# PSUM-resident tanh/silu, joined bf16 transposes, one bias matmul per bank and column-wise weight pieces in an eight-core HGRN2 / gMLP step

## The chip, the cores and the metric

One Trainium2 chip, eight cores, one program on all of them. Each core takes one prompt of 2048 tokens and 16 decode sequences of 4 tokens (64 sample rows); nothing is exchanged between cores. The metric is device microseconds of the slowest core. On a core, TensorE (PE) multiplies, VectorE (DVE), ScalarE (ACT) and GpSimd (POOL) do the element work, and SyncE (SP) only issues transfers. POOL also issues every transfer that converts float32 to bfloat16 on the way.

## The reference, cut to what matters

```python
# layer 0 (HGRN2), per head of 128
q = silu(x @ Wq); log_f = log(lb + (1 - lb) * sigmoid(x @ Wf)); v = x @ Wi; gate = x @ Wg
cum = cumsum(log_f) within a chunk; q_dec = q * exp(cum); k_inv = (1 - f) * exp(-cum)
o = causal(q_dec k_inv^T) v + q_dec S;  S = exp(cum_last) * S + k_end^T v
o = o * rsqrt(mean(o^2) + eps) * gnorm * silu(gate);  x = LN(ALPHA * x + o @ w_out_a)
# layer 1 (chunked gMLP, chunks of 128 positions, 16 groups of 128 channels)
u, v = gelu(x @ Wu), layer_norm(gelu(x @ Wv));  z = x @ Wz
mixed[t, g] = sum_s tril(W_s[g])[t, s] v[s, g] + b_s[g, t]
x = LN(ALPHA * x + (u * mixed * silu(z)) @ w_out_b)
```

Outputs are x after both layers, the HGRN2 states and the normalised v rows of the samples.

## The kernel before

The prompt is worked in two halves of 1024 tokens (`for sbi in range(2)`). A half goes through five stages.

1. **Layer 0**: for each of 16 heads two *units* (`l0_prompt`, 512 tokens each, `bi` 0 and 1). A unit projects four times: `proj(1)` (forget), `proj(0)` (query), `proj(3)` (gate), each 8 matmuls of 512 columns (row name `PS<-XT,WH 128x512`), and v, 32 matmuls of 128 columns (`PS<-WH,XT`). ACT makes tanh, silu and silu out of the three banks, into tiles `tz`, `tq`, `tg` in SBUF (L585, L587, L589), and `lf` by Ln (L590). DVE scans `lf` into `C` (L613, L615), ACT takes exponentials (L619, L620), then come `Bb` = (tz+1)·lf on DVE (L624) and `Ab` = tq·C on POOL (L622). PE transposes `Bb` with `identB`, makes scores from `Bb` and `Ab` (`PS<-ARENA 128x64`, `64x64`), and the state update (`PS<-ARENA 128x128`); DVE chains the states (L651, L656) and writes the outgoing one (L663). PE makes the output (`PS<-SCO,ARENA`), and `l0_out` normalises it with one matmul by ones (`PS<-ARENA,onesB`). Eight heads of each half (0 to 7 in the first, 8 to 15 in the second) also have a *sample* part (`l0_sample`), with 64 columns (`XTS`), its own `Bb` on DVE (L696) and its 2048-wide state work (L704, L721 on DVE, L711 on ACT, L723 on POOL). I call such a head a sample head.
2. **First output projection** (`outproj_ln`): per tile of 128 rows 2 x 16 matmuls by `WBIG` (holding `woa`), LayerNorm on DVE, then `transposes` of the float32 result `X1` by `identF` into `XT`, in two banks of four.
3. **uz, first eight groups** (`uz`), then the **v tiles** (`v_tile`, `WBIG` holding `wv`): gelu, LayerNorm over 2048, mixing matmuls `PS<-WST,ARENA` with, for every group, one bias matmul of two rows (`PS<-RR,LL`).
4. **uz, second eight groups**, while `WBIG` is reloaded with `wob`.
5. **Second output projection**; in the first half of the prompt, `x_tile` loads and transposes the next 1024 tokens beside it.

Nothing in the code fixes the order on the engines. Every operation is recorded with a cost and a priority; `Plan.schedule` sorts them by its own clock into one in-order stream per engine, with eight PSUM banks to hand out, and `Plan.emit` writes them with their semaphore waits. An operation marked `port` is kept apart from POOL's in that clock; `early` moves a transfer forward. A bank asked for by a projection (`front`) is given only while more than `RESERVE` = 3 banks are idle, unless it is the next in the recorded order. In layer 0 the tiles `tz`, `tq`, `lf`, `C` have two copies, `A`, `B`, `V`, `tg` three.

Every transfer is issued from L147, every matmul from L318 (the transposes of whole tiles from L545). `lbc` holds the constants of the forget gate: two small loads, the second recorded behind the first, then four DVE operations and one Ln (L528); no Ln of a unit (L590) can run before that.

## Time and profile before

| | |
|---|---|
| median of 3 runs | 1588.03 us (1545.05 to 1633.83) |
| profiled execution | 1545.5 us |
| its span on the slowest core | 1544.4 us (other cores 1519.1 to 1537.5) |
| busy: PE, DVE, ACT, POOL | 1360.9, 988.1, 780.3, 610.2 us |
| mean granted TensorE clock, all cores | 0.926 to 0.935 |

The profiled execution lies 0.5 us above the lowest of the three runs and 2.7% below their median. Busy times are of one core. A busy PE is not PE at its peak, since ends of matmuls are modelled; the start of one row to the start of the next is the safer measure, and is used below.

### The profile page before, as it was taken

Reading aid. Unit: us, or ns where it says so; the run is one execution under the profiler, and the core shown is the slowest. Engines: PE = TensorE matmul, PEld = TensorE weight load, DVE = VectorE, ACT = ScalarE, POOL = GpSimd, SP = SyncE. Lnnn points to the kernel's source line nnn. Section 1 sums busy time; section 2 is a strip of 40 time slices with the busy share of each in tenths; the row PEclk is TensorE's granted clock in tenths of the full one; section 3 lists DMA queues with packets and bytes.
Section 4 is the critical chain, followed back from the end, with each engine's and each line's share of the span. In section 5 each row is a group of like instructions: output and inputs, shape, how many; then the busy total and the mean of one; then the engine's idle time right before and its main releaser. Section 6 shows DMA issues by size and latency. Waiting matters only on the chain.

```text
span 1544.4 us, 25656 instructions; the slowest of 8 cores (1519.1 to 1544.4 us)
## 1 busy us (share of the span) xinstructions
PE 1360.9 (88%) x9798; PEld 755.0 (49%) x9798; DVE 988.1 (64%) x1905; ACT 780.3 (51%) x1423; POOL 610.2 (40%) x696
## 2 busy tenths in 40 slices
PE   6778888888979979999999898888888997998997
PEld 3445454555535434544455555555553553444443
DVE  1566857666767415863767777676777742586467
ACT  1656776776841324533157787676673132444410
POOL 2244755434430314563014554554543042476400
PEclk9788798999979989999999999879887998998999
DMA  8466765533322662095344444445343175216212
GB/s 198 102 131 106 154 129 103 115 55 56 56 55 69 98 107 42 1 186 114 120 127 73 86 86 86 98 116 136 84 114 111 62 113 94 54 25 118 50 42 75
DMA packets 42631, 144.69 MB, mean 94 GB/s; under 512 B 5392, under 2 KB 7440, under 8 KB 42512
## 3 DMA queue, kind: packets, MB, share of 16 engines
q0 software_dynamic: 21296, 76.70, 30.3%
...
## 4 chain that ended last, share of the span: by engine, by line
PE 50%; DVE 21%; ACT 14%; DMA 8%; POOL 4%; issue 2%; SPq 0%; DVEq 0%; POOLq 0%; ACTq 0%
PE PS L318 49%; DMA WBIG<-wv 4%; DVE ARENA L613 4%; DVE ARENA L815 3%; DVE ARENA L615 2%; DMA WH<-wuz 2%; DVE ARENA L624 2%; DVE ARENA L656 2%; PE PS L545 2%; ACT ARENA L675 2%; ACT ARENA L590 1%; ACT ARENA L676 1%; DVE ARENA L677 1%; ACT L675 1%; DMA ARENA<-xp 1%
## 5 line engine op out<-in xcount | busy, mean ns | idle before, releaser
L318 PE MATMUL PS<-XT,WH 128*128 128x512 bf16 x2560 | 601.7, 389 | 5.7 <-ACT ARENA L585 1.9
L318 PEld LDWEIGHTS PS<-XT,WH 128*128 128x128 bf16 x2560 | 248.1, 100 | 293.7 <-issue 36.0
L318 PE MATMUL PS<-WBIG,OT 128*128 128x512 bf16 x1024 | 229.5, 384 | 2.3 <-issue 1.3
L318 PEld LDWEIGHTS PS<-WBIG,OT 128*128 128x128 bf16 x1024 | 100.6, 99 | 124.0 <-issue 11.0
L318 PE MATMUL PS<-ARENA 128*128 128x128 bf16 (+5 forms) x1360 | 127.0, 224 | 31.9 <-DVE ARENA L703 7.8
L318 PE MATMUL PS<-WH,XT 128*128 128x128 bf16 x2048 | 135.1, 228 | 0.0
L318 PE MATMUL PS<-WBIG,XT 128*128 128x512 bf16 x512 | 119.6, 391 | 17.6 <-DMA WBIG<-wv 17.3
L318 PEld LDWEIGHTS PS<-WH,XT 128*128 128x128 bf16 x2048 | 127.9, 103 | 7.1 <-issue 1.0
L679 POOL TENSOR_TENSOR OT<-ARENA 128x512 bf16<-128x512 f32 x64 | 84.6, 1322 | 115.2 <-DVE ARENA L677 115.2
L743 DVE BATCH_NORM_STATS2 ARENA<-ARENA 128x6 f32<-128x512 f32 (+1 forms) x136 | 93.8, 690 | 51.7 <-ACT ARENA L811 47.5
L786 DVE SCALAR_TENSOR_TENSOR ARENA<-ARENA,PS 128x512 f32<-128x512 f32 (+1 forms) x80 | 46.2, 592 | 115.6 <-ACT ARENA L785 115.5
L598 DVE CAST ARENA<-PS 128x512 bf16<-128x512 f32 (+1 forms) x80 | 48.1, 602 | 106.6 <-PE PS L318 106.4
L318 PEld LDWEIGHTS PS<-ARENA 128*128 128x128 bf16 (+2 forms) x1360 | 82.8, 107 | 66.2 <-issue 51.8
L817 POOL TENSOR_TENSOR ARENA<-ARENA,GB 128x512 bf16<-128x512 f32 (+1 forms) x68 | 85.2, 1284 | 45.3 <-DVE ARENA L815 45.3
L613 DVE TENSOR_TENSOR_SCAN ARENA<-scm,ARENA 128x64 f32<-128x64 f32 x256 | 90.4, 412 | 14.2 <-ACT ARENA L590 14.0
L617 POOL TENSOR_TENSOR ARENA<-ARENA 128x4 f32<-128x4 f32 x64 | 18.3, 286 | 200.3 <-DVE ARENA L615 199.1
L622 POOL TENSOR_TENSOR ARENA<-ARENA 128x512 bf16<-128x512 f32 x64 | 81.7, 1278 | 36.1 <-ACT ARENA L620 34.1
L318 PEld LDWEIGHTS PS<-WBIG,XT 128*128 128x128 bf16 x512 | 49.4, 100 | 80.0 <-issue 25.6
L677 DVE SCALAR_TENSOR_TENSOR ARENA<-PS,gnc,ARENA 128x512 f32<-128x512 f32 (+1 forms) x80 | 51.5, 650 | 53.8 <-ACT ARENA L676 53.5
L815 DVE TENSOR_SCALAR ARENA<-ARENA 128x512 f32<-128x512 f32 (+1 forms) x68 | 78.8, 1228 | 7.6 <-ACT ARENA L747 7.6
L659 POOL TENSOR_TENSOR ARENA<-ARENA 128x384 bf16<-128x384 f32 x64 | 65.7, 1027 | 44.3 <-DVE ARENA L656 44.0
L318 PE MATMUL PS<-identB,ARENA 128*128 128x128 bf16 (+1 forms) x272 | 32.1, 242 | 57.6 <-DVE ARENA L624 48.2
(145 smaller groups left out, 2108.9 us busy)
## 6 DMA issues: line engine op xcount, KB each, us to landing
...
WBIG<-wv POOLq DMA_DIRECT2D x16, 512.0 KB, 24.9
...
```

The lines of the kernel that those rows point to most:

```text
L318: return lambda t: t.matmul(out(), lhsT=lhsT, rhs=rhs, start=start, stop=stop, skip_group_check=True)
L598: V(lambda v, b=b: v.tensor_copy(out=Vt[0:rows, 0:ntile * 128], in_=b.v(ntile * 128, rows)), (b,), (Vt,), c_dve(ntile * 128))
L613: S.rec("dve", [lambda v, n=n: v.tensor_tensor_scan(out=Dm[:, n, 65:129], data0=scm[:, 1:65], data1=L3[:, n, 64:128], initial=0.0, op0=ALU ...
L622: P(lambda e: e.tensor_tensor(out=Ab[:].rearrange("p (c t) -> p c t", t=128), in0=tq[:].rearrange("p (c t) -> p c t", t=128), in1=Dt, op=A ...
L659: P(lambda e: e.tensor_tensor(out=T3[:, n0:4, :], in0=Pst[:, n0:4, :], in1=G[:, n0:4].rearrange("p (c o) -> p c o", o=1).to_broadcast([128 ...
L675: A(lambda a: a.activation(out=rs[:, 0:N], in_=b.v(N), func=AF.Ln, scale=1.0 / 128.0, bias=epsc), (b, lbc), (rs,), c_act(N), "ln")
L677: V(lambda v: v.scalar_tensor_tensor(out=rs[:, 0:N], in0=bo.v(N), scalar=gnc[:, h:h + 1], in1=rs[:, 0:N], op0=ALU.mult, op1=ALU.mult), (bo ...
L679: P(lambda e: e.tensor_tensor(out=ot, in0=rs[:, 0:N], in1=tg[:, 0:N], op=ALU.mult), (rs, tg), otb, c_pool(N))
L743: V(lambda v, c=c, ap=ap: v.bn_stats(out=st[0:rows, c * 6:(c + 1) * 6], in_=ap), (pb,), (st,), 0.69)
L786: V(lambda v: v.scalar_tensor_tensor(out=T3[:, 0:N], in0=T3[:, 0:N], scalar=1.0, in1=bk[1].v(N), op0=ALU.add, op1=ALU.mult), (T3, bk[1]), ...
L815: V(lambda v, nb=nb: v.tensor_scalar(out=vg[nb][0:rows, :], in0=vg[nb][0:rows, :], scalar1=st[0:rows, 24:25], scalar2=st[0:rows, 26:27], o ...
L817: P(lambda e, nb=nb: e.tensor_tensor(out=ng[nb][0:rows, :], in0=vg[nb][0:rows, :], in1=GB[0:rows, nb * 512:(nb + 1) * 512], op=ALU.mult), ...
```

## The change

- **tanh and silu stay in PSUM.** `tz` and `tq` are no longer tiles: ACT writes them back into the bank of their projection, and `Bb` and `Ab` read them there. Both are now on DVE (POOL is not given PSUM operands). The outgoing state (L663) moves from DVE to POOL. The room in SBUF goes to a third copy of `lf` and `C`.
- **Transposes in bf16, one bank.** All eight 128x128 transposes of a tile go into one bank as bf16, by `identB`. `X1` is first copied to bf16 by ACT (`X1B`); the input tiles arrive in bf16, so `x_tile` loads go from SP's queue to POOL's.
- **Bias.** A bank of the mixing holds four groups; its four bias matmuls of 2 rows x 128 columns become one of 5 rows x 512 columns (9 rows for the samples). `LL` holds the four row vectors and a row of ones, `RR` a block diagonal of column sums and the bias row; both are prepared in layer 0, with `LNG` used as the mask, so `lnload(0)` moves from head 2 to head 4.
- **Big weights by output columns.** A piece of `WBIG` now holds 512 output columns: a v bank (`nb`) needs two pieces in place of all eight, half an output projection four.
- Planner marks: the two 1024-wide LayerNorm operations and the last product of uz are marked `port`, two costs differ.

```diff
-        for nm in ("tz", "tq", "lf"):
-            f32(nm, 0)
+        f32("lf", 0)
...
+        f32("lf", 2)
+        F["C", 2] = c0v.get("C2", [128, 520], F32)
...
+        XST = [c4v.get("XST%d" % k, [128, 1024], BF16) for k in range(4)]
...
-            S.dma("sp", stg[0:rows, 0:1024], src, stg, True, rows * 4096, early=400)
+            S.dma("pool", stg[0:rows, :].rearrange("p (a b) -> p a b", b=512), src.rearrange("p (a b) -> p a b", b=512), stg, True, rows * 4096, early=400)
...
+            b = bank(True)
+            bb = lambda: b.v().bitcast(BF16)
+            T([lambda t, kc=kc: t.transpose(bb()[:, kc * 128:kc * 128 + rows], stg[0:rows, kc * 128:(kc + 1) * 128], identB[0:rows, 0:rows])
+               for kc in range(8)], (stg, identB), (b,), 0.48)
...
+            if src is wv:
+                part = src[:, :].rearrange("p (k c) -> p k c", c=2048)[:, (k % 2) * 4:(k % 2) * 4 + 4, (k // 2) * 512:(k // 2 + 1) * 512]
+            else:
+                part = src[:, :].rearrange("p (e f) -> p e f", f=1024)[:, (k % 4) * 4:(k % 4) * 4 + 4, (k // 4) * 512:(k // 4 + 1) * 512]
...
-            b = proj(1)
-            A(lambda a, b=b: a.activation(out=tz[:, 0:N], in_=b.v(N), func=AF.Tanh, scale=-0.5), (b,), (tz,), c_act(N), "tanh")
+            tz = proj(1)
+            A(lambda a: a.activation(out=tz.v(N), in_=tz.v(N), func=AF.Tanh, scale=-0.5), (tz,), (tz,), c_act(N), "tanh")
...
-            P(lambda e: e.tensor_tensor(out=Ab[:].rearrange("p (c t) -> p c t", t=128), in0=tq[:].rearrange("p (c t) -> p c t", t=128), in1=Dt, op=ALU.mult),
-              (tq, C), (Ab,), c_pool(512))
-            V(lambda v: v.scalar_tensor_tensor(out=Bb[:], in0=tz[:], scalar=1.0, in1=lf[:], op0=ALU.add, op1=ALU.mult),
-              (tz, lf), (Bb,), 0.66, port=True)
+            V(lambda v: v.scalar_tensor_tensor(out=Bb[:], in0=tz.v(), scalar=1.0, in1=lf[:], op0=ALU.add, op1=ALU.mult),
+              (tz, lf), (Bb,), c_dve(512))
+            V(lambda e: e.tensor_tensor(out=Ab[:].rearrange("p (c t) -> p c t", t=128), in0=tq.v().rearrange("p (c t) -> p c t", t=128), in1=Dt, op=ALU.mult),
+              (tq, C), (Ab,), c_dve(512))
...
-            V(lambda e: e.tensor_scalar(out=sout, in0=Pst[:, 4, :], scalar1=C[:, 516:517], scalar2=None, op0=ALU.mult), (Pst, C), (sbuf2,), 0.25, port=True)
+            P(lambda e: e.tensor_scalar(out=sout, in0=Pst[:, 4, :], scalar1=C[:, 516:517], scalar2=None, op0=ALU.mult), (Pst, C), (sbuf2,), 0.6)
...
-                T([MM(lambda b=b: b.v(512, rows), xt[:, kc, :], wb_raw[:, kc, nb * 512:(nb + 1) * 512], kc == 0, kc == 7) for kc in range(8)],
-                  (xb, *WBIG), (b,), 8 * c_mm(512))
+                T([MM(lambda b=b: b.v(512, rows), xt[:, kc, :], wb_raw[:, nb * 2 + kc // 4, (kc % 4) * 512:(kc % 4) * 512 + 512], kc == 0, kc == 7) for kc in range(8)],
+                  (xb, *WBIG[nb * 2:nb * 2 + 2]), (b,), 8 * c_mm(512))
...
-                  [MM(lambda b=b, g=g: b.v(tw, 128, (g % gpb) * tw), LL[(g // 8) * 64:(g // 8) * 64 + 2, (g % 8) * 128:(g % 8 + 1) * 128],
-                      Rs[(g // 8) * 64:(g // 8) * 64 + 2, (g % 8) * tw:(g % 8 + 1) * tw], False, True) for g in gs],
+                  [MM(lambda b=b: b.v(), Ls, Rj, False, True)],
...
+                xbt = X1B[n % 2]
+                A(lambda a, ti=ti, rows=rows, xbt=xbt: a.activation(out=xbt[0:rows, :], in_=X1[ti][0:rows, :], func=AF.Copy), (X1[ti],), (xbt,), c_act(1024))
+                transposes(ti, xbt, 1)
```

Since the planner sorts the whole program, the streams differ nearly everywhere. Two places on PE and one on SP are shown.

PE in layer 0 of the second half, inside one sample head, before: `XT,WH` are projections, `identB` the transpose of `Bb`, `ARENA 128x64` and `64x64` the scores, `ARENA 128x128` the state update, `SCO` the output.

```order
L318 MATMUL PS<-XT,WH 128x512 x24
L318 MATMUL PS<-SCO,ARENA 128x128 x4
L318 MATMUL PS<-ARENA 128x128 x4
L318 MATMUL PS<-WH,XT 128x128 x32
L318 MATMUL PS<-ARENA,onesB 128x512
L318 MATMUL PS<-XT,WH 128x512 x24
L318 MATMUL PS<-identB,ARENA 128x128 x4
L318 MATMUL PS<-ARENA 128x64 x4
L318 MATMUL PS<-ARENA 64x64 x4
L318 MATMUL PS<-ARENA 128x128 x4
```

The same place after.

```order
L318 MATMUL PS<-XT,WH 128x512 x8
L318 MATMUL PS<-identB,ARENA 128x128 x4
L318 MATMUL PS<-XT,WH 128x512 x8
L318 MATMUL PS<-ARENA 128x64 x4
L318 MATMUL PS<-ARENA 64x64 x4
L318 MATMUL PS<-ARENA 128x128 x4
L318 MATMUL PS<-XT,WH 128x512 x8
L318 MATMUL PS<-WH,XT 128x128 x32
L318 MATMUL PS<-SCO,ARENA 128x128 x4
```

The three projections that stood in one block are spread: one stands between the transpose of `Bb` and the scores, one before the output.

PE at the start of the v tiles, first half, before (`XT,WH x8` is half a uz step here, `WBIG,XT x8` one v bank).

```order
L318 MATMUL PS<-XT,WH 128x512 x24
L545 MATMUL PS<-identF,ARENA 128x128 x8
L318 MATMUL PS<-XT,WH 128x512 x104
L318 MATMUL PS<-WBIG,XT 128x512 x48
L318 MATMUL PS<-XT,WH 128x512 x128
```

After.

```order
L318 MATMUL PS<-XT,WH 128x512 x32
L549 MATMUL PS<-identB,ARENA 128x128 x8
L318 MATMUL PS<-XT,WH 128x512 x96
L318 MATMUL PS<-WBIG,XT 128x512 x88
L318 MATMUL PS<-XT,WH 128x512 x128
```

The same 128 uz matmuls stand ahead of the first v bank; behind it come eleven v banks in place of six.

SP's queue at the start of the program, before.

```order
L147 DMA ARENA<-xp 128x1024 x4
L147 DMA lbc<-lbl 128x16
L147 DMA gnc<-gnm 128x16
L147 DMA LNG<-lng 128x1024
L147 DMA LNB<-lnb 128x1024
L147 DMA ARENA<-xs 64x1024
L147 DMA ARENA<-xp 128x1024 x3
L147 DMA lbc<-lbl 128x16
```

After.

```order
L147 DMA ARENA<-s 128x1024 x2
L147 DMA lbc<-lbl 128x16
L147 DMA gnc<-gnm 128x16
L147 DMA LNB<-lnb 128x1024
L147 DMA lbc<-lbl 128x16
```

The input tiles are gone from it (they head POOL's queue, before the first head's weights), two loads of sample states stand in front, and the second `lbc` load has moved up.

## Rows read from the trace of the kernel before

**Rows 1.** Busy time by stage: stretch, its length, then PE, PEld, DVE, ACT, POOL, clock.
```profile
60.70:275.00 214.30, 180.31 (x1549) 106.63 (x1550) 142.39 (x322) 146.07 (x272) 109.95 (x140) 0.85 0.64 123
275.00:449.40 174.40, 143.55 (x1270) 89.91 (x1269) 126.94 (x310) 125.89 (x206) 77.73 (x90) 0.92 0.36 69
551.60:655.00 103.40, 102.67 (x583) 49.61 (x584) 61.85 (x83) 45.81 (x79) 43.89 (x38) 0.97 0.21 37
777.00:945.00 168.00, 155.97 (x1385) 95.72 (x1383) 118.55 (x295) 127.76 (x204) 72.15 (x91) 1.00 0.45 91
945.00:1168.00 223.00, 182.63 (x1659) 116.36 (x1657) 163.72 (x363) 152.79 (x294) 113.15 (x120) 0.84 0.44 107
```

**Rows 2.** The same view: one sample head, and eight units without samples.
```profile
1067.30:1095.94 28.64, 24.47 (x221) 15.92 (x220) 20.24 (x46) 19.18 (x37) 14.82 (x16) 0.86 0.43 114
853.48:929.74 76.26, 69.73 (x652) 43.73 (x650) 56.84 (x145) 61.10 (x99) 39.01 (x49) 1.00 0.47 87
```

**Rows 3.** Waits of PE, 40 to 440 us, the longest: total, times, longest one.
```profile
PE PS L318 <- DVE ARENA L624: 29.9, 16, 5.1
```

**Rows 4.** Groups by line and shape: busy us, mean ns of one, idle before.
```profile
L622 POOL TENSOR_TENSOR ARENA<-ARENA 128x512 bf16<-128x512 f32 x64 | 81.7, 1278 | 36.1 <-ACT ARENA L620 34.1 <-ACT ARENA L621 1.5
L624 DVE SCALAR_TENSOR_TENSOR ARENA<-ARENA 128x512 bf16<-128x512 f32 x64 | 59.3, 927 | 8.9 <-ACT ARENA L619 8.5
L786 DVE SCALAR_TENSOR_TENSOR ARENA<-ARENA,PS 128x512 f32<-128x512 f32 x64 | 43.9, 687 | 112.7 <-ACT ARENA L785 112.7
L663 DVE TENSOR_SCALAR SC<-ARENA 128x128 f32<-128x128 f32 x32 | 27.9, 871 | 0.9
L663 DVE TENSOR_SCALAR ARENA<-ARENA 128x128 f32<-128x128 f32 x32 | 18.7, 585 | 1.1
L654 POOL TENSOR_SCALAR ARENA<-SC,ARENA 128x128 bf16<-128x128 f32 x16 | 10.4, 648 | 0.0
```

**Rows 5.** Timeline of PE in that sample head: start, us, operation.
```profile
1077.28 1.95 PE L318 MATMUL PS<-WH,XT 128*128 128x128 bf16 x32
...
1093.34 3.29 PE L318 MATMUL PS<-WH,XT 128*128 128x128 bf16 x32
```

**Rows 6.** Timeline of the start of the program, by engine.
```profile
22.63 7.87 PE L318 MATMUL PS<-XT,WH 128*128 128x512 bf16 x24 [1.12 <-DVE XT L554]
...
23.56 0.33 SPq L147 DMA_DIRECT2D lbc<-lbl  x1
...
45.12 1.28 ACT L528 ACT_TABLE_LOAD   x1
...
50.71 0.58 PE L318 MATMUL PS<-identB,ARENA 128*128 128x128 bf16 x4 [5.11 <-DVE ARENA L624]
```

**Rows 7.** Timeline of PE, second half: a float32 tile transpose and what follows.
```profile
1243.09 1.04 PE L545 MATMUL PS<-identF,ARENA 128*128 128x128 f32 x8
1243.96 3.62 PE L318 MATMUL PS<-XT,WH 128*128 128x512 bf16 x16
```

**Rows 8.** Timeline of PE: bias matmuls in a v tile, and 512-column matmuls.
```profile
668.36 0.39 PE L318 MATMUL PS<-RR,LL 2*128 2x128 bf16 x4
668.69 0.40 PE L318 MATMUL PS<-WST,ARENA 128*128 128x128 bf16 x4
...
1431.46 7.07 PE L318 MATMUL PS<-XT,WH 128*128 128x512 bf16 x32
1438.37 0.63 PE L318 MATMUL PS<-XTS,WH 128*128 128x64 bf16 x16
```

**Rows 9.** Timeline of PE at the first v bank of each half; landing of the first eight wv pieces.
```profile
551.63 8.55 PE L318 MATMUL PS<-WBIG,XT 128*128 128x512 bf16 x27 [9.36 <-DMA WBIG<-wv]
...
1282.42 7.95 PE L318 MATMUL PS<-WBIG,XT 128*128 128x512 bf16 x25 [7.93 <-DMA WBIG<-wv]
...
DMA to landing us min/median/max: 6.9/24.9/34.0
```

**Rows 10.** Timeline of PE: uz weights behind the wob pieces, first half.
```profile
694.62 7.07 PE L318 MATMUL PS<-XT,WH 128*128 128x512 bf16 x32 [0.78 <-DMA WH<-wuz]
```

122 lines of the change are left out of this document (68 added, 54 removed).

## The prediction

> **What bounds the kernel now.** I read the busy table by stage first, because the share over the whole span (PE 88%) hides two kinds of stage. From 551.6 to 655 us PE is busy 102.67 of 103.40 us: the gMLP stages are PE's, and only less PE work or a hole filled shortens them. Layer 0 is different [rows 1]: its four stretches take 214.3, 174.4, 168.0 and 223.0 us and leave PE idle for 34.0, 30.9, 12.0 and 40.4 us, 117 us together. No engine is full there; the worst of the others, DVE in the last stretch, is busy 163.72 of 223.00. So the layer is bound by the chain through the engines and by how the fixed order spaces it. A sample head takes 28.64 us with PE busy 24.47 at a granted clock of 0.86, while eight units without samples take 76.26 us (9.53 each) at 1.00 [rows 2]. The low clock adds: 32 matmuls of 128 columns take 1.95 us in one place of that head and 3.29 in another [rows 5]. What PE waits for first by name is `Bb`: 29.9 us in 16 waits [rows 3]. Last I read the timeline at the seams, where PE stands still for transfers: 9.36 and 7.93 us for `wv` [rows 9].
>
> **The change, part by part.** Each term is made against the profiled execution, 1545.5 us (span 1544.4 and 1.1 around it).
>
> *Layer 0.* `Ab` leaves POOL, where one took 1278 ns. The nearest row for a DVE operation with one PSUM operand of that size is L786, 687 ns; I take it for both `Ab` and `Bb`, so `Bb` falls from 927 ns by 240. The outgoing state leaves DVE, (871+585)/2 = 728 ns [rows 4]. Per unit DVE does 687 - 240 - 728 = -281 ns, 18 us less over 64 units. POOL loses 1278 ns and gains the state, whose nearest row is its own 128-wide L654, 648 ns: -630 a unit. The path from the exponentials to the scores was 1278 ns on POOL after the second exponential; it is now 687 after it, or 2 x 687 after the first. Some 0.5 us of latency goes. A sum of latencies is no time, though: PE's idle time has to be filled, and the order shows with what. Where three projections stood in a block and the transpose, scores and output followed bare, one projection now stands between each pair. It costs PE 8 x 0.216 = 1.73 us (32 matmuls start 6.91 us apart [rows 8]), as long as the mean wait for `Bb`, 29.9/16 = 1.87. I therefore count on half of PE's idle time in the two stretches with sample heads, (34.0 + 40.4)/2 = **-37 us**, and on a quarter in the other two, where the blocks were already split, (30.9 + 12.0)/4 = **-11 us**. The ends: all 117 us at best; at worst nothing, or a loss, which is a rival below. ACT writing into PSUM has no row; its reads from PSUM and SBUF are both in use, I take no difference.
>
> On ports a rule bears: the mean of L624 is 927 ns against 687 for L786, though both pass 512 elements; the first has two SBUF operands and POOL at work beside it [rows 4]. The Trainium skill (GPSIMD Engine Reference, Key points) says that POOL shares its SBUF interfaces with VectorE and contends with DVE operations with two SBUF inputs. The trace agrees as far as these two rows go; by the rule the scans would gain a little too, which I leave out.
>
> *Start.* The first transpose of `Bb` runs at 50.71 us, having waited 5.11; before it the Ln of the gate constants needs the second `lbc` load, issued only at 23.56, and its table is loaded at 45.12 [rows 6]. SP's queue no longer carries the input tiles, so `lbc` stands behind 1 MB in place of 2, and the second load need not wait for three more tiles. Input tiles and weights share POOL's queue, so the first projection (22.63) stays within some 3 us. On the other side, ACT and DVE reach the `lbc` operations earlier in their order, and would block on them if it came late. Between +3 and -20 I take **-8 us**.
>
> *Transposes.* Eight float32 ones take 0.87 us from start to start [rows 7]; eight bf16 of 128 columns 8 x 1.95/32 = 0.49 [rows 5]. That is 0.38 us on 17 tiles of `X1` and 8 input tiles beside the second projection, all in PE-bound stages: **-9 us**. The copy to bf16 on ACT is hidden behind the next tile's 32 matmuls (6.91 us), since ACT is nearly idle there; only its latency at the last tile counts, and 96 uz matmuls cover it.
>
> *Bias.* Four of 128 columns take 0.33 us, one of 512 takes 0.216 [rows 8]: 0.114 x 64 = 7.3 us. The v tiles also keep DVE and POOL busy in turn, so some of it becomes waiting. Between 0 and -7 I take **-4 us**.
>
> *wv by columns.* Now 9.36 + 7.93 us idle, and then slow matmuls: 27 in 8.55 us and 25 in 7.95 where 0.216 each would be 5.8 and 5.4 [rows 9]. Together 22.5 us. The pieces land from 6.9 to 34.0 us after their issue, one after the other, so the first two are there long before PE asks, at 542.3. The last two are asked for with the fourth bank, three banks (5.2 us) later, so up to 4.2 and 2.7 us of wait stay: 22.5 - 6.9 = 15.6 at least if the clock stays up. Between -9 and -22 I take **-17 us**.
>
> *Queue.* POOL's queue now carries input tiles between the `wob` pieces and the uz weights, on which PE already waits 0.78 us [rows 10]. Two tiles ahead of the first weights; a piece takes (34.0 - 6.9)/7 = 3.9 us and a tile is half of one: **+3 us**, 0 to 8.
>
> Sum: -37 - 11 - 8 - 9 - 4 - 17 + 3 = -83, so 1545.5 - 83 = **1462 us**. That is 5.4% below the profiled execution and 8% below the median of the three runs, which is itself 2.7% above the profiled one.
>
> **Rivals.**
>
> *Layer 0 gives nothing* (the chain, not the spacing, is the limit, and DVE's order takes up what POOL lost). For it: DVE is busy 20.24 of 28.64 us in a sample head and waits in order. Then only the rest counts: -8 - 9 - 4 - 17 + 3 = -35, **1510 us**.
>
> *Layer 0 gives all.* PE's holes close, and its clock rises with them, as in the stretch at 1.00: -35 - 117 = -152, **1393 us**. Against it: even that best stretch has 12.0 us idle.
>
> *Slower: banks.* `tz` and `tq` hold two of eight banks from the projection through Ln, scan and exponentials to `Bb` and `Ab`, up to a unit's own time (28.64/2 = 14 us), where each was free after one ACT operation. If a projection then finds no bank, PE waits where it now has filler. The price of such a wait is the present one for `Bb`, 1.87 us: on the 32 units of sample heads, where the state work wants banks as well, +60 - 35 gives 1570 us; on all 64 units +120 - 35 gives **1630 us**. It decides from 35/64 = 0.55 us a unit. Against it: the planner knows the eight banks and found an order with the projections spread; for it: that order holds only if DVE keeps the planned times. The Trainium skill (ScalarE: Activation LUTs, Step-by-step) calls PSUM the lower-latency destination for ScalarE, with the caveat that this helps only if TensorE doesn't need most of PSUM. No row shows a ScalarE write to PSUM; the caveat is this rival.
>
> **Chances.** Forecast (1425 to 1500) 0.58; layer 0 nothing 0.20; all 0.09; banks 0.08; the change's terms mostly cancelled, about 1540, 0.05. A measurement of this kernel tells 2% (31 us) from no change, so below 1514.6 is faster: the first, the third and 0.6 of the second, 0.79. Slower, above 1576, is the upper part of the banks case, 0.07. The rest, 0.14, is within 2%. The range goes from the middle between forecast and best case, with the other terms at their good ends, 1405, to layer 0 without gain and start and queue at their bad ends, 1525.
>
> **What would show it.** In the trace after, a sample head should take 26 to 27 us with PE's idle time near 2 us; waits of PE for `Bb` under 1 us each; DVE's `Ab` and `Bb` near 690 ns. At the v tiles no wait for `wv` over 4 us and no slow matmuls behind it. Tile transposes 0.5 us, the first transpose of `Bb` near 40 us. I am wrong if projections in layer 0 wait for DVE (a bank), if `Ab` in PSUM takes clearly over 0.7 us, or if the `lbc` operations block ACT at the start.

## The result, and the profile after

The changed kernel takes 1498.23 us (median of four runs, 1495.74 to 1506.17) beside 1566.54 us for the kernel before in the same session. The ratio of the comparable runs is 0.972, 95% interval 0.967 to 0.978: 2.8% or some 43 us faster. Forecast were 83. The direction was right and the size was not. In some executions one die ran at a lower clock; such runs are left out of all comparisons, and such a die (of e4 and e5) out of the table of stages.

The page of the changed kernel begins so:

```profile
span 1505.1 us, 25226 instructions; the slowest of 8 cores (1479.1 to 1505.1 us)
...
PE 1338.7 (89%) x9592; PEld 715.4 (48%) x9592; DVE 931.3 (62%) x1930; ACT 832.1 (55%) x1468; POOL 573.2 (38%) x709
```

ScalarE rose from 780.3 to 832.1 us. Most of that is table loads (`ACT_TABLE_LOAD`, between functions that do not share a table): 140 of 1283 ns instead of 106, 43.6 of the 51.8 us. Busy time by stage, to be laid beside [rows 1], then one sample head [rows 2]:

```profile
54.40:255.00 200.60, 167.44 (x1536) 100.51 (x1536) 138.33 (x327) 153.60 (x269) 99.81 (x136) 0.91 0.61 130
255.00:423.00 168.00, 145.48 (x1326) 89.39 (x1326) 116.48 (x308) 135.47 (x221) 67.24 (x91) 0.99 0.43 72
744.50:905.00 160.50, 143.63 (x1258) 87.14 (x1255) 101.93 (x274) 120.57 (x191) 59.15 (x86) 0.97 0.45 83
905.00:1138.40 233.40, 196.00 (x1803) 117.37 (x1804) 166.34 (x396) 177.22 (x320) 98.51 (x120) 0.90 0.46 107
...
1067.00:1095.00 28.00, 23.16 (x221) 13.96 (x220) 21.86 (x54) 22.50 (x40) 11.61 (x14) 0.94 0.46 118
```

In the first half PE's idle time falls from 64.9 us (34.0 + 30.9) to 55.7. In the second it is 54.3 where it was 52.4. Over all four stretches the idle time fell by 7.3 us, from 117.2 to 109.9, and PE's busy time by 9.9, at a better clock in three of them. The head says it in small: it leaves PE idle for 28.00 - 23.16 = 4.8 us, where [rows 2] have 28.64 - 24.47 = 4.2. All that the head gained is busy time of PE, 24.47 to 23.16 us, with the granted clock at 0.94 where it was 0.86. The groups that answer to [rows 4]:

```profile
L593 ACT ACTIVATE ARENA<-PS,lbc 128x512 f32<-128x512 f32 x64 | 49.2, 771 | 0.4
L628 DVE TENSOR_TENSOR ARENA<-PS,ARENA 128x512 bf16<-128x512 f32 x64 | 43.9, 688 | 8.7 <-ACT ARENA L624 7.7 <-ACT PS L590 0.5
L626 DVE SCALAR_TENSOR_TENSOR ARENA<-PS,ARENA 128x512 bf16<-128x512 f32 x64 | 43.7, 683 | 24.0 <-ACT ARENA L623 23.4
L667 POOL TENSOR_SCALAR ARENA<-ARENA 128x128 f32<-128x128 f32 x32 | 19.9, 621 | 0.1
```

The prices were forecast well (687 for `Ab` and `Bb`, 648 for the state). So the miss is not in them. VectorE's scans fell too, from 412 to 343 ns each, some 18 us over 256 of them; the prediction named that and left it out. Where PE waits in the first layer 0, beside [rows 3], and then the wait of the scan over the whole program, which was 14.0 us (L613 for L590) before:

```profile
PE PS L318 <- DVE ARENA L626: 17.6, 12, 3.5
PE PS L318 <- ACT ARENA L676: 10.8, 16, 0.9
PE PS L318 <- ACT ARENA L679: 4.0, 5, 1.9
...
DVE ARENA L617 <- ACT ARENA L593: 54.4, 26, 4.6
```

The wait for `Bb` fell from 29.9 to 17.6 us, but two on ScalarE's share of the head norm (the squares, L676, and the Ln of their sum, L679) grew from 7.2 and 2.6 us in the same window to 10.8 and 4.0, and VectorE's scan now stands behind ScalarE's Ln (L593). From 40 to 1140 us the two norm waits went from 8.9 and 5.9 us to 20.1 and 12.2, and the one for `Bb` from 44.5 to 33.7. Most of the wait for L679 is one of projections, over the whole program, before and then after:

```profile
L318 PE MATMUL PS<-XT,WH 128*128 128x512 bf16 x2560 | 601.7, 389 | 5.7 <-ACT ARENA L585 1.9 <-DVE XT L554 1.1 <-ACT ARENA L675 0.9
```
```profile
L318 PE MATMUL PS<-XT,WH 128*128 128x512 bf16 x2560 | 619.3, 396 | 20.5 <-ACT ARENA L679 10.3 <-DMA WH<-wia 5.7 <-DVE ARENA L652 1.2
```

A projection reads nothing that L679 writes; what it can wait for there is the PSUM bank that L679 frees when it has read the norm sum. So part of the banks rival did come: in layer 0 the projections' own idle time went from 3.8 to 14.6 us.

PE's timeline at the places of [rows 6, 7, 9]: the first projection, the first transpose of `Bb`, a tile's eight transposes and what follows, then the last v bank that waits in each half.

```profile
24.66 7.89 PE L318 MATMUL PS<-XT,WH 128*128 128x512 bf16 x24 [5.66 <-DMA WH<-wia]
...
45.39 0.58 PE L318 MATMUL PS<-identB,ARENA 128*128 128x128 bf16 x4
...
520.27 17.39 PE L318 MATMUL PS<-WBIG,XT 128*128 128x512 bf16 x72 [3.45 <-DMA WBIG<-wv]
...
729.36 0.61 PE L549 MATMUL PS<-identB,ARENA 128*128 128x128 bf16 x8
729.81 1.46 PE L318 MATMUL PS<-WBIG,OT 128*128 128x512 bf16 x6
...
1246.16 13.31 PE L318 MATMUL PS<-WBIG,XT 128*128 128x512 bf16 x48 [7.05 <-DMA WBIG<-wv]
```

The first transpose of `Bb` came 5.3 us earlier, though the first projection came 2.0 us later: with the input tiles ahead of them in POOL's queue, the first head's weights (`wia`) are now waited for, 4.8 to 6.3 us on the eight cores, where no core waited for them before. A transposed tile takes 0.45 us in place of 0.87. But `wv` is still waited for: 3.45 us in the first half, and 0.83 + 7.05 in the second, which had 7.93.

### The profile page after: what moved, and what is told of

Same layout as the page of the kernel before. It is cut to its first block, busy times and chain, and to the rows that moved or that the text cites. A ratio compares the mean times of both kernels' runs of the same rounds, so it can differ in the third digit from the quotient of the medians.

```text
span 1505.1 us, 25226 instructions; the slowest of 8 cores (1479.1 to 1505.1 us)
## 1 busy us (share of the span) xinstructions
PE 1338.7 (89%) x9592; PEld 715.4 (48%) x9592; DVE 931.3 (62%) x1930; ACT 832.1 (55%) x1468; POOL 573.2 (38%) x709
## 3 DMA queue, kind: packets, MB, share of 16 engines
q0 software_dynamic: 42304, 81.03, 35.6%
## 4 chain that ended last, share of the span: by engine, by line
PE 56%; ACT 17%; DVE 13%; DMA 6%; POOL 5%; issue 2%; ACTq 0%; POOLq 0%; DVEq 0%
PE PS L318 56%; DMA WBIG<-wv 5%; ACT L593 2%; DVE ARENA L617 2%; DVE ARENA L619 2%; POOL ARENA L821 2%; ACT ARENA L676 2%; ACT ARENA L593 2%; DMA WH<-wia 1%; DVE ARENA L819 1%; ACT ARENA L679 1%; ACT ARENA L623 1%; ACT ARENA L592 1%; DVE ARENA L626 1%; DVE ARENA L660 1%
## 5 line engine op out<-in xcount | busy, mean ns | idle before, releaser
L318 PE MATMUL PS<-XT,WH 128*128 128x512 bf16 x2560 | 619.3, 396 | 20.5 <-ACT ARENA L679 10.3
L318 PEld LDWEIGHTS PS<-WBIG,OT 128*128 128x128 bf16 x1024 | 99.5, 98 | 120.1 <-issue 5.2
L318 PE MATMUL PS<-ARENA 128*128 128x128 bf16 (+4 forms) x1360 | 116.4, 213 | 22.8 <-DVE ARENA L628 5.7
L318 PE MATMUL PS<-WH,XT 128*128 128x128 bf16 x2048 | 129.2, 223 | 0.0
L318 PEld LDWEIGHTS PS<-WH,XT 128*128 128x128 bf16 x2048 | 122.2, 100 | 7.6 <-issue 0.7
L683 POOL TENSOR_TENSOR OT<-ARENA 128x512 bf16<-128x512 f32 x64 | 81.7, 1277 | 97.2 <-DVE ARENA L681 96.9
L663 POOL TENSOR_TENSOR ARENA<-ARENA 128x384 bf16<-128x384 f32 (+1 forms) x64 | 63.2, 988 | 139.9 <-DVE ARENA L660 139.4
L617 DVE TENSOR_TENSOR_SCAN ARENA<-scm,ARENA 128x64 f32<-128x64 f32 x256 | 72.3, 343 | 54.6 <-ACT ARENA L593 54.4
L318 PEld LDWEIGHTS PS<-ARENA 128*128 128x128 bf16 (+2 forms) x1360 | 76.8, 102 | 59.0 <-issue 43.7
L318 PEld LDWEIGHTS PS<-WBIG,XT 128*128 128x128 bf16 x512 | 50.2, 101 | 78.9 <-issue 28.0
L815 ACT ACTIVATE ARENA<-PS 128x512 f32<-128x512 f32 (+1 forms) x68 | 40.3, 596 | 78.8 <-PE PS L318 66.1
L750 ACT ACTIVATE ARENA<-ARENA,lbc 128x1 f32<-128x1 f32 (+1 forms) x51 | 14.8, 292 | 122.5 <-DVE ARENA L749 116.0
L788 ACT ACTIVATE ARENA<-PS 128x512 f32<-128x512 f32 (+1 forms) x80 | 41.6, 523 | 73.9 <-PE PS L318 72.9
L601 DVE CAST ARENA<-PS 128x512 bf16<-128x512 f32 (+1 forms) x80 | 48.0, 602 | 54.2 <-PE PS L318 54.2
L681 DVE SCALAR_TENSOR_TENSOR ARENA<-PS,gnc,ARENA 128x512 f32<-128x512 f32 (+1 forms) x80 | 51.7, 651 | 44.5 <-ACT ARENA L680 44.2
L147 POOL DMA_DIRECT2D WH<-wia x64 | 36.5, 573 | 102.6 <-issue 71.9
```

The lines of the kernel that those rows point to most:

```text
L318: return lambda t: t.matmul(out(), lhsT=lhsT, rhs=rhs, start=start, stop=stop, skip_group_check=True)
L601: V(lambda v, b=b: v.tensor_copy(out=Vt[0:rows, 0:ntile * 128], in_=b.v(ntile * 128, rows)), (b,), (Vt,), c_dve(ntile * 128))
L617: S.rec("dve", [lambda v, n=n: v.tensor_tensor_scan(out=Dm[:, n, 65:129], data0=scm[:, 1:65], data1=L3[:, n, 64:128], initial=0.0, op0=ALU ...
L663: P(lambda e: e.tensor_tensor(out=T3[:, n0:4, :], in0=Pst[:, n0:4, :], in1=G[:, n0:4].rearrange("p (c o) -> p c o", o=1).to_broadcast([128 ...
L681: V(lambda v: v.scalar_tensor_tensor(out=rs[:, 0:N], in0=bo.v(N), scalar=gnc[:, h:h + 1], in1=rs[:, 0:N], op0=ALU.mult, op1=ALU.mult), (bo ...
L683: P(lambda e: e.tensor_tensor(out=ot, in0=rs[:, 0:N], in1=tg[:, 0:N], op=ALU.mult), (rs, tg), otb, c_pool(N))
```

## A table of stages, for all kernels

Each trace gives the time of the first matmul of each stage. I take its median over the cores and subtract neighbours. S ends with the first norm sum (a matmul against `onesB`), L0a with the first output projection, Oa with the first v bank, Va with layer 1's output projection, M with the first norm sum of the second half; L0b, Ob and Vb repeat the stages, and E, the last output projection, is 71.8 or 71.9 us in all kernels. "Loads" are table loads.

| kernel | ratio | S | L0a | Oa | Va | M | L0b | Ob | Vb | loads |
|---|---|---|---|---|---|---|---|---|---|---|
| before | 1 | 59.3 | 387.3 | 99.8 | 171.7 | 81.7 | 364.5 | 108.7 | 190.5 | 106 |
| after | 0.9722 | 54.2 | 371.7 | 89.1 | 174.0 | 85.6 | 356.9 | 100.9 | 188.7 | 140 |
| e1 layer 0 only | 0.985 | 56.0 | 367.9 | 99.7 | 171.6 | 79.9 | 364.7 | 111.2 | 189.4 | 144 |
| e2 all but layer 0 | 0.9847 | 53.8 | 387.2 | 93.3 | 172.1 | 78.7 | 368.9 | 99.2 | 186.1 | 114 |
| e3 contiguous pieces | 0.9634 | 53.7 | 372.2 | 89.3 | 165.0 | 85.6 | 351.2 | 102.0 | 185.7 | 140 |
| e4 row pieces | 0.9794 | 53.0 | 370.6 | 98.2 | 172.8 | 86.8 | 353.2 | 107.2 | 189.6 | 140 |
| e5 before, one table | 0.9666 | 61.4 | 365.7 | 99.8 | 172.4 | 80.1 | 330.3 | 113.7 | 190.2 | 30 |
| e6 after, one table | 0.9436 | 55.3 | 353.2 | 90.7 | 170.0 | 78.9 | 334.9 | 99.1 | 187.2 | 28 |
| e7 transposes only | 0.9895 | 54.3 | 383.9 | 97.1 | 171.4 | 78.7 | 365.6 | 105.0 | 190.2 | 110 |
| e8 bias only | 1.0051 | 58.6 | 394.7 | 100.5 | 172.4 | 81.7 | 364.0 | 107.6 | 189.7 | 108 |
| e9 engine moves only | 1.0087 | 56.9 | 382.3 | 97.4 | 172.4 | 81.8 | 385.3 | 106.4 | 190.6 | 115 |
| e10 contiguous only | 0.9904 | 58.5 | 387.1 | 92.6 | 168.9 | 81.7 | 363.4 | 103.7 | 188.9 | 106 |
| e11 e3, other order | 0.9429 | 55.1 | 368.4 | 88.9 | 168.0 | 81.0 | 332.3 | 102.4 | 179.6 | 175 |
| e12 e3, reserve 1 | 0.9665 | 54.9 | 377.7 | 90.5 | 168.3 | 84.1 | 344.3 | 102.9 | 185.0 | 128 |
| e13 before, other order | 0.9758 | 60.4 | 374.3 | 97.0 | 186.2 | 81.0 | 336.2 | 107.3 | 180.9 | 164 |
| e14 e11, old layer 0 | 0.9469 | 53.0 | 373.1 | 89.4 | 166.6 | 78.9 | 338.9 | 99.9 | 180.8 | 157 |
| e15 e1, two buffers | 0.991 | 56.2 | 377.4 | 99.5 | 172.1 | 79.9 | 362.7 | 109.1 | 190.0 | 140 |
| e16 e3, weight 1.0 | 0.9804 | 54.1 | 381.6 | 90.6 | 168.7 | 78.2 | 375.9 | 104.0 | 177.7 | 178 |
| e17 e3, weight, reserve | 0.9478 | 54.8 | 360.4 | 89.8 | 165.4 | 78.2 | 349.4 | 98.3 | 180.2 | 168 |
| e18 e11, old bias | 0.9432 | 57.6 | 367.7 | 87.6 | 167.8 | 82.5 | 330.5 | 102.4 | 179.4 | 176 |

One hundredth of the ratio is 15.4 us. The stages are of one execution each. How far they can be trusted show kernels whose layer 0 is nearly the same stream: before and e10 differ by 1.1 us in L0b, after, e3 and e4 by up to 5.7. Work can also cross the edge between M and L0b, since the edge is the first norm sum: from e2 to after L0b falls by 12.0 us, M and L0b together by 5.1.

## Experiments: the parts by themselves

**e1, the layer-0 part alone.** The change's hunks in `l0_front`, `l0_prompt`, `l0_sample` and their buffers, on the kernel before; their core, shortened:

```diff
-  A(activation(out=tz[:, 0:N], in_=b.v(N), func=AF.Tanh, scale=-0.5), ...)
+  A(activation(out=tz.v(N), in_=tz.v(N), func=AF.Tanh, scale=-0.5), ...)   # tq alike
-  P(tensor_tensor(out=Ab, in0=tq, in1=Dt, mult))
+  V(tensor_tensor(out=Ab, in0=tq.v(), in1=Dt, mult))
```

> The kernel before with the layer-0 part alone (tanh and silu left in PSUM, third lf and C, Ab on VectorE, the state scaled on GpSimd); transposes, bias, big weights as before. Theory A (the gain of layer 0 was real in the first half of the program and lost in the second because ScalarE changes its table more often: 106 loads before, 140 after): about 19 us less than before, ratio 0.985 to 0.99, with 135 to 145 table loads and the gain in the first 500 us alone. Theory B (the part is worth the 48 us of the prediction, and another part of the change, the finer weight pieces, takes it back in the second half): ratio about 0.97, both halves gain 20 us or more. Theory C (the part is worth nothing by itself, because four PSUM banks are now held through the scan): ratio 0.995 to 1.01.

Measured 1515.49 and 1520.74 us against 1541.6 (mean of five), ratio 0.985, of two runs and without an interval: 23 us, half of the 48 forecast. L0a falls by 19.4 us and L0b by nothing (364.5 to 364.7), as theory A has it, with 144 loads. Windows of L0a and L0b on core 6 of before and core 4 of e1:

```profile
58.70:448.20 389.50, 324.16 (x2818) 196.39 (x2819) 270.12 (x631) 273.10 (x479) 188.07 (x230) 0.88 0.50 99
802.00:1165.00 363.00, 310.45 (x2845) 195.51 (x2846) 265.41 (x621) 263.52 (x471) 183.12 (x204) 0.90 0.48 98
```
```profile
57.20:425.40 368.20, 315.44 (x2873) 188.60 (x2874) 251.58 (x631) 293.55 (x495) 163.12 (x220) 0.93 0.53 103
777.70:1140.50 362.80, 309.99 (x2856) 188.67 (x2856) 252.82 (x624) 281.53 (x486) 149.34 (x195) 0.94 0.42 96
```

PE's idle time in L0a goes from 65.3 to 52.8 us and its busy time, at a better clock, from 324 to 315. In L0b the idle time is 52.6 and then 52.8, though VectorE and POOL each do less.

**e2, all but layer 0.** The changed kernel with the hunks of e1 undone.

> The changed kernel with layer 0 as before (tanh and silu copied to SBUF, Ab on GpSimd, the state scaled on VectorE). Theory A: the rest is worth the start, the transposes, the bias and the v wait, about 24 us, ratio 0.98 to 0.988, and about 106 table loads. Theory B: the rest is worth little or costs, ratio 0.995 or more. Theory C: the rest is worth all of the 43 us measured, ratio 0.97 to 0.975.

Measured 0.9847 (0.976 to 0.993), 24 us. With e1's 23 that makes 47 beside the 43 of the whole: within the intervals the two add up, and neither is seen to take the other's gain (against theories B and C). The interval is wide because one of the four runs is 19 us longer than the rest; without it e2 is at 0.982, 28 us.

**e7, transposes only**, and **e8, bias only**, each on the kernel before, with the change's hunks for them alone, shortened:

```diff
-  transposes(ti, X1[ti], 1)                      # e7; the input tiles alike
+  A(activation(out=xbt, in_=X1[ti], func=AF.Copy)); transposes(ti, xbt, 1)
-  [MM(b.v(tw, ...), LL[2 rows, g], Rs[2 rows, g], False, True) for g in gs]   # e8
+  [MM(b.v(), Ls, Rj, False, True)]
```

> The kernel before with bf16 transposes joined in and the x tiles loaded through GpSimd's queue, nothing else. As the prediction had it: 8 us at the start and 9 us in the two halves, ratio 0.989. As the traces of before and after read (start 5 us earlier, the rest 4 to 7): 0.992. If the load through GpSimd's queue with its cast delays the weights of the first heads, the start gains nothing and the ratio is 0.995 or more.

Measured 0.9895 (0.986 to 0.993), 16 us where 17 were forecast: 5.0 in S, 2.7, 3.0 and 3.7 in Oa, M and Ob, the rest in L0a. The first weights `wia` are waited for here too, 6.6 to 7.8 us on all cores, and `wuz` for 0.7 to 2.6 us on five of them.

> The kernel before with the mixing bias as one 512-column matmul per bank, nothing else. The prediction had 4 us, ratio 0.997. From the stage times of after, where the v stage is not shorter (171.7 and 190.5 us before, 172.8 and 189.6 with row pieces) it is worth nothing: ratio 1.000 within 0.003. It removes 206 matmuls; if TensorE's count matters there, the v stages shorten by 3 us each.

Measured 1.0051 (1.003 to 1.007): 8 us slower. The v stages are as long as before; L0a is 7.4 us longer, in which only the part's small set-up and another order differ. A v tile of e8, PE's timeline:

```profile
622.87 0.39 PE L318 MATMUL PS<-WST,ARENA 128*128 128x128 bf16 x4
623.18 0.38 PE L318 MATMUL PS<-RR,LL 5*128 5x512 bf16 x1
623.50 0.40 PE L318 MATMUL PS<-WST,ARENA 128*128 128x128 bf16 x4
```

Between two groups of mixing matmuls one matmul of 512 columns takes 0.32 us from start to start, and four of 128 take 0.33 in [rows 8]. Over all cores the medians at the full clock are 0.317 and 0.325.

**e9, engine moves only.** On the kernel before:

```diff
-  P(tensor_tensor(out=Ab, in0=tq, in1=Dt, mult))
+  V(tensor_tensor(out=Ab, in0=tq, in1=Dt, mult))     # tq, tz still in SBUF
-  V(tensor_scalar(out=sout, in0=Pst, scalar1=C[:, 516:517], mult))
+  P(tensor_scalar(out=sout, in0=Pst, scalar1=C[:, 516:517], mult))
```

> The kernel before with only the moves between engines of the layer-0 part: Ab computed on VectorE and the outgoing state scaled on GpSimd, while tanh and silu still go to SBUF and lf and C keep two buffers. The whole layer-0 part was worth 0.985. If what pays is that tz and tq stay in PSUM (cheaper reads, a wait of GpSimd's port gone) and the third buffers, this run gains nothing or loses, ratio 0.998 to 1.01. If what pays is that Ab no longer waits in GpSimd's queue, it keeps most, ratio 0.985 to 0.99, and both layer-0 stages fall as they did with the whole part (387 to 368 us, 365 to 365).

Measured 1.0087 (1.006 to 1.012), 13 us slower: L0a 5 shorter, L0b 21 longer. The engine moves alone lose. Their prices on VectorE, both operands still in SBUF:

```profile
L624 DVE TENSOR_TENSOR ARENA<-ARENA 128x512 bf16<-128x512 f32 x64 | 58.0, 907 | 8.9 <-ACT ARENA L620 8.8
L622 DVE SCALAR_TENSOR_TENSOR ARENA<-ARENA 128x512 bf16<-128x512 f32 x64 | 50.0, 781 | 8.7 <-ACT ARENA L619 8.5
```

So of the 244 ns by which `Bb` fell in the change (927 to 683), 146 came already with `Ab` gone from POOL, and 98 with an operand in PSUM; `Ab` on VectorE is cheap (688) only from PSUM.

**e15, the layer-0 part with two buffers.** The edit, against e1:

```diff
-  f = {nm: F[nm, u % 2] for nm in ("rs", "osq", "Ke", "Tb", "Pst")}
-  f.update({nm: F[nm, u % 3] for nm in ("lf", "C", "A", ...)})
+  f = {nm: F[nm, u % 2] for nm in ("lf", "C", "rs", "osq", "Ke", "Tb", "Pst")}
+  f.update({nm: F[nm, u % 3] for nm in ("A", ...)})
```

> The kernel before with the layer-0 part (0.985 alone) but lf and C in two buffers again instead of three; the engine moves alone were at 1.0087. If the gain over those is tanh and silu left in PSUM, this run is at 0.985 to 0.99; if it is the third buffers (a front that can start while the unit before last still reads its lf and C), it is at 1.0 or more.

Measured 0.991 (0.989 to 0.993). So the step from the engine moves (1.009) to tanh and silu in PSUM is worth 27 us, though the planner's costs of the two operations differ as well, and the third buffers about 9 more (e1, without an interval). Each has its own order of the work, and the values hold for these orders.

## Experiments: the weight pieces

**e3, contiguous pieces.** The load becomes `src[:, k * 2048:(k + 1) * 2048]` again, from weights laid out like this:

```diff
-wv = c(wb[:, 2048:4096].reshape(8, 128, 2048).transpose(1, 0, 2)...)
+wv = c(wb[:, 2048:4096].reshape(2, 4, 128, 4, 512).transpose(2, 3, 0, 1, 4)...)   # woa, wob alike
```

> The changed kernel with wv and both output weights laid out ahead in memory so that each column piece is one contiguous 8 KB stretch per partition, as the row pieces of the kernel before were; nothing else differs. If the finer packets (32208 under 2 KB against 7440) cost the v stage its gain, the wait at the first v bank of the second half falls from 7.1 to below 2 us and the slow first v tiles become short, the whole 5 to 15 us less than after (ratio to before 0.962 to 0.969). If the packets don't matter and the pieces are simply queued too late, the wait stays at 6 to 8 us and the ratio is that of after, 0.972 within 0.003.

Measured 0.9634 (0.959 to 0.968), a further 14 us. Unlike the other edits, those of the pieces leave the planner's order almost as it was, so e3, e4 and e10 compare like with like. The waits for `wv` are gone in both halves, and no slow matmuls follow: 88 in 19.16 us are 0.218 each, where after's first 72 took 0.242.

```profile
518.48 19.16 PE L318 MATMUL PS<-WBIG,XT 128*128 128x512 bf16 x88
...
1222.96 17.43 PE L318 MATMUL PS<-WBIG,XT 128*128 128x512 bf16 x80
```

DMA issues from 480 to 760 us, size and median time to landing, first of after, then of e3:

```profile
WBIG<-wv POOLq DMA_DIRECT2D x8, 512.0 KB, 26.8
```
```profile
WBIG<-wv POOLq DMA_DIRECT2D x8, 512.0 KB, 20.5
```

The queue, for the same 81.03 MB, first of after, then of e3:

```profile
q0 software_dynamic: 42304, 81.03, 35.6%
```
```profile
q0 software_dynamic: 23872, 81.03, 32.5%
```

The Trainium skill (DMA: Bandwidth & Descriptors, Specifications) gives 512 bytes as the least transfer for line rate; by that rule neither layout loses. The runs differ: the same bytes in fewer packets landed 6.3 us sooner. A row of a strided piece has 2 KB, of a contiguous one 8 KB. Over both halves the median to landing is 28.1 us in e2, strided, and 20.3 and 21.0 in e14 and e4, contiguous. Va also differed between cores with the strided pieces (164.3 to 177.8 us), and hardly with contiguous ones here (164.2 to 165.8); other orders with contiguous pieces have up to 5.3 us (e17).

**e4, row pieces** in the changed kernel, and **e10, contiguous column pieces alone** on the kernel before.

```diff
# shortened; wv's piece
-  part = src...[:, (k % 2) * 4:(k % 2) * 4 + 4, (k // 2) * 512:(k // 2 + 1) * 512]
+  part = src[:, k * 2048:(k + 1) * 2048]         # e4, weights laid out as before
```

> The changed kernel with the big weights in row pieces again, as before. If the column pieces are worth what their waits show (6 us) this is 6 us slower than after, ratio to before about 0.976; if they were worth the 17 us of the prediction, about 0.983. A rival: the finer packets cost as much as the earlier start gives, and the ratio stays at 0.972. A second rival: the order that the planner writes depends on when it thinks the pieces land, and with row pieces it comes out so differently that most of the 43 us is gone, ratio 0.99 or more.

Measured 0.9794 (0.975 to 0.984): the strided column pieces are worth 11 us, 9.1 in Oa, where the wait for `wv` comes, and 6.3 in Ob, less some us that other stages are longer.

> The kernel before with the big weights in pieces by output columns, laid out contiguous, nothing else. The steps between the changed kernel with row pieces, with column pieces and with contiguous ones were 0.9794, 0.9722 and 0.9634, so 0.016 or 25 us for all of it; additive, this run is at 0.984, with 9 us in the stage from the first output projection to the first v bank and 6 in the second one's, 7 in the first v stage and 4 in the second. If it only paid beside the other parts (a later start of the wait), it is at 0.99 or more.

Measured 0.9904 (0.987 to 0.994), 15 us: Oa -7, Ob -5, Va -3, Vb -2. In the changed kernel row to contiguous was 25 us.

## Experiments: why layer 0 gave half

**e5 and e6, no table changes in layer 0.** In both kernels each Ln and Exp of layer 0 becomes Tanh, same shapes, so the output is not the reference's. The planner prices table changes, so it also writes another order for each. One of the hunks, shortened:

```diff
-  A(activation(out=lf, in_=tz, func=AF.Ln, scale=nc1, bias=c0), ..., "ln")
+  A(activation(out=lf, in_=tz, func=AF.Tanh, scale=nc1, bias=c0), ..., "tanh")
```

> The kernel before with every Ln and Exp of layer 0 replaced by Tanh of the same shape, so that tanh, silu and these all sit in one table; the output is no longer the reference's. Some 30 table loads are left of 106, that is 76 fewer, 98 us of ScalarE. If the loads stand on the path in the kernel before (theory A has them dearer after, not before) the two layer-0 stages fall from 387 and 365 us by 10 to 40 us each; if ScalarE's loads are hidden there, by under 5 each. This run is the base for the next one.

> The changed kernel with the same replacement (output not the reference's). What counts is its distance from the run before it: with the table loads out of both, theory A (the change's gain in layer 0 is eaten by 34 more table loads) says that the layer-0 part shows its full worth, the two layer-0 stages together 40 us or more shorter than those of the kernel before with one table (against 23 us with the loads), and the ratio to the kernel before is lower than that of the previous run by 0.04 or more. If the loads are not what eats it (held PSUM banks, or the order), the distance stays at 20 to 25 us in layer 0, about 0.028 in all.

Measured 0.9666 (0.963 to 0.970) and 0.9436 (0.940 to 0.948). The distance is 0.023, not 0.04. L0a and L0b together are 8 us shorter in e6 than in e5; with the loads in place the change made them 23 us shorter. **Theory A falls** in the form in which it was put: with the loads out of both, the layer-0 part is not worth 40 us there but 8. What a load costs is not shown by this. Without 76 of them the kernel before is 51 us shorter, 0.68 us for each, but its order has changed as widely as that of e11 below, and an order alone moved as much. L0b of e5 (core 5), then of e6 (core 6):

```profile
779.30:1110.10 330.80, 298.48 (x2840) 185.61 (x2841) 255.47 (x615) 211.66 (x424) 183.50 (x203) 0.96 0.52 106
```
```profile
749.50:1084.50 335.00, 296.35 (x2861) 185.91 (x2860) 261.06 (x624) 215.05 (x429) 165.26 (x197) 0.97 0.49 103
```

With the loads gone from both, the layer-0 part gives 12.5 us in L0a and nothing in L0b.

**e12, one bank in reserve**, **e11, another order.** Three numbers of the planner, on e3. They set in which order it writes the same operations; e12 changes the last only.

```diff
-  cands.append((s + 1.5 * pen, o.prio, i, s + pen))     # weight of a table change
+  cands.append((s + 1.0 * pen, o.prio, i, s + pen))
-  SLACK = 0.25
+  SLACK = 0.24
-  RESERVE = 3
+  RESERVE = 1
```

> The changed kernel with contiguous pieces (0.9634), only the number of banks that the planner keeps in reserve before it opens a bank of the front is 1 instead of 3; 128 table loads. If the banks held by tz and tq delay the fronts (rival: banks), the two layer-0 stages shorten from 372 and 351 us by 5 us or more each, ratio 0.957 or lower. If they don't, the ratio stays within 0.005 of 0.9634: then it also shows how far another order moves the time by itself.

Measured 0.9665 (0.954 to 0.979): L0a 6 longer, L0b 7 shorter. With one of the four runs 17 us longer than the rest, it can't be told from e3.

> The changed kernel with contiguous pieces (0.9634) in another order: the three numbers with which the planner weighs a table change (1.5 to 1.0), keeps slack (0.25 to 0.24) and keeps banks in reserve (3 to 1) are changed, the work is the same; 175 table loads instead of 140. If table loads cost their time (theory A, 1.28 us each on the path), 35 more are 20 to 45 us slower, ratio 0.975 to 0.99. If most of them lie beside other work and the place of the waits decides, 0.95 to 0.965.

Measured 0.9429 (0.939 to 0.946), 32 us less than e3, with 35 table loads more. The Trainium skill (ScalarE: Activation LUTs, Table sets: the hidden batching unit) says to batch activation calls by table set; by that rule e11 should lose. Here e11 is, with e18, the fastest kernel with the reference's output, and 5.7% ahead of the kernel before.

**e13, the kernel before in that order**, and **e14, e11 with layer 0 as before.**

> The kernel before with the same three numbers of the planner as in the other-order run (1.0, 0.24, 1), the work unchanged; 164 table loads instead of 106. If the order pays by itself, whatever the work (2.1 hundredths with the change in), the ratio is 0.975 to 0.985. If it only pays because the change made the chain from scan to Bb shorter and the banks longer held, it is 0.995 or more; with the loads at full price 1.01 or more.

Measured 0.9758 (0.974 to 0.978): 37 us from three numbers and no change of work, nearly what the whole change gave. L0b falls from 364.5 to 336.2, L0a by 13.0 and Vb by 9.6, while Va grows by 14.5. Its windows (core 5), L0b first, beside those of core 6 of before under e1:

```profile
803.00:1138.10 335.10, 295.56 (x2870) 184.20 (x2871) 270.01 (x624) 282.38 (x489) 182.67 (x205) 0.97 0.47 107
60.60:434.70 374.10, 310.38 (x2774) 186.47 (x2772) 271.65 (x633) 300.51 (x500) 188.22 (x228) 0.91 0.57 103
```

Of 28 us in L0b, 13 are PE's idle time (52.6 to 39.5) and 15 its busy time, with the granted clock at 0.97 instead of 0.90. The clock and the busy time don't always go together: L0b of e1 above has 0.94 with the idle and the busy time of the kernel before. The longest waits of PE in L0b, kernel before (core 6), then e13 (core 5):

```profile
PE PS L318 <- DVE ARENA L624: 15.6, 9, 3.6
PE PS L318 <- DVE ARENA L703: 4.9, 5, 1.2
```
```profile
PE PS L318 <- DVE SCO L639: 8.3, 5, 3.8
PE PS L318 <- POOL ARENA L622: 8.2, 8, 3.8
PE PS L318 <- DVE ARENA L696: 6.6, 6, 2.2
PE PS L318 <- DVE ARENA L624: 5.6, 8, 1.5
```

> The other-order kernel (0.9429) with layer 0 as before. Its distance from 0.9429 is the worth of the layer-0 part in this order. In the old order it was 0.0125 (0.9847 against 0.9722) to 0.015 (alone). If the old order hid a part of what the prediction counted (48 us, 0.031), this run is at 0.970 or more; if the part is worth 20 us in any order, it is at 0.955 to 0.96; if the order had given what the part gives, at 0.945.

Measured 0.9469 (0.945 to 0.948). In this order the layer-0 part is worth 0.004, about 6 us (the intervals, 0.945 to 0.948 and 0.939 to 0.946, touch), not the 19 to 23 of the old one.

**e16, e17 and e18** take e11 apart: weight alone, weight with reserve (slack as before), and e11 with the bias in 128-column matmuls.

> The changed kernel with contiguous pieces (0.9634), of the planner's numbers only the weight of a table change lowered from 1.5 to 1.0 (some 178 table loads). All three numbers together gave 0.9429, the reserve alone 0.9665. If ScalarE's readiness to change its table is what shortens the second layer-0 stage (351 to 332 us), it does so here: ratio 0.94 to 0.95. If it needs the smaller reserve of banks as well, the ratio is 0.96 or more, and the loads show as a cost.

> The same with the weight at 1.0 and the reserve at 1, the slack still 0.25 (some 168 loads). If these two are the cause together, 0.94 to 0.95, as with all three. If the slack of 0.24 mattered, which would mean that the order is moved by accidents of ties and not by a rule, over 0.955.

> The other-order kernel (0.9429) with the mixing bias in 128-column matmuls as before. The bias part alone cost 0.5 hundredths in the old order, though a v tile took as long, and the loss lay in the first layer-0 stage (387 to 395 us). If that was an accident of the old order, this run is at 0.940 to 0.945 as well; if the part's setup work costs in any order, at 0.938.

Measured 0.9804 (0.978 to 0.983), 0.9478 (0.944 to 0.951) and 0.9432 (0.941 to 0.945). A low weight loses 26 us beside a reserve of three banks (0.9634 to 0.9804) and wins some 29 beside a reserve of one (0.9665 to 0.9478; 24 without the long run of e12); neither number has a price of its own. PE's longest wait in e16, from 40 to 1140 us, is one for ScalarE's squares of the head norm, 20.4 us in e3 and 7.1 in e11:

```profile
PE PS L318 <- ACT ARENA L673: 39.3, 36, 2.3
```

e3, e11, e12, e16 and e17 do the same work. Their L0b takes 351, 332, 344, 376 and 349 us. The bias part that cost 8 us alone costs nothing in e18's order.

## Why the prediction was right in direction and wrong in size

**What bounds the kernel.** Not contradicted: what paid at and behind the first v bank was a wait taken away, and no engine is full in layer 0 before or after. The order moves Va and Vb as well (e13, +14.5 and -9.6 us).

**Layer 0, -48 us: the step that failed.** The prices stood. Wrong was the step from them to time: "I therefore count on half of PE's idle time in the two stretches with sample heads ... and on a quarter in the other two". I took projections placed between the dependent matmuls as cover, and latency saved as idle time filled. Of 117 us idle the whole change took 7, not 48. The sample head, which was to take 26 to 27 us with 2 idle, takes 28.0 with 4.8, and the mean wait for `Bb`, which was to fall under 1 us, went from 1.87 to 1.47 (17.6/12). Alone the part gave 23 us (e1), none of it in the second half; as the last part added, 19 (e2 to after); in a better order 6 (e14 to e11). What stood in its place was said in the prediction and then not priced: the order "shows with what" the idle time is filled, and each edit makes the planner write another. Three of its numbers, on the unchanged work, moved L0b by 28 us (e13), more than all saved latencies did.

What PE no longer waited for `Bb` (43.1 to 33.7 us over both layers 0) it waited for ScalarE's squares of the head norm (8.0 to 19.9) and, in projections, for a bank (L679, 0.9 to 10.3). The latter is the sign that the prediction had named for its banks rival, with ScalarE in place of VectorE behind it. The banks are thus a part of the miss, though no loss: values in PSUM pay net (e9, e15), and e11 is the faster kernel though its projections still stand idle for 9.2 us in layer 0. That 34 more table loads alone ate the gain, my first theory, does not fit e5, e6 and e11; what a load costs is not settled, since every run that changes their number changes the order as well (38 more and 26 us slower in e16, 58 more and 37 us faster in e13).

**Start -8 and transposes -9.** Right together, 16 us in e7. The start gave 5, within its bounds: the wait of 5.11 us for `Bb` went, and one of 5.7 for the first weights came, which was not in the sum by name; the first projection came 2.0 us later, where some 3 were allowed for. The three stages with tile transposes gave 9.4.

**Bias -4.** Wrong. The 0.216 us for 512 columns is from a long block of such matmuls [rows 8]; a single one between mixing groups takes 0.32 (e8), as long as what it replaces. The right row to look at would have been the neighbours' spacing, not the block's.

**wv by columns -17.** Mis-sized: 11 us (e4). The step "the first two are there long before PE asks" holds, but I took the landing times of row pieces for column pieces. Strided pieces come in many more packets and land later, the last one 40.4 and 42.4 us after its issue in place of 34.0, so 3.5 and 7.9 us of wait stayed on the profiled core, where up to 4.2 and 2.7 were allowed for. With contiguous ones the wait is 0 and the term 25.

**Queue +3.** Not seen as a net loss in e7, whose input tiles take that queue. PE's longest wait for `wuz` on any core did grow, from 0.8 us to 3.2, so the term is of the right size; it was not tried by itself.

By single runs the sum is -23 - 16 - 11 + 8 = -42 us (the 11 of the pieces from the changed kernel), beside 43 measured; that the parts sum so well is partly luck, since the layer-0 part alone is worth 6 to 23 by the order. Of the rivals "layer 0 gives nothing" (-35) came nearer than the forecast; its reason, that the spacing is not what limits, was wrong too, since another order alone gave 37 us.

**Still open.** Why a low weight of table changes needs the smaller reserve of banks is not settled; e16 and e17 show only that it does. Nor is it known which of the moved instructions in L0b matter, nor why the part gave nothing there by itself. And e11 is the best of those tried, with no evidence that it is the best order.
